# Small parameters of a fused four-layer block: packed on the way in, loaded in place, and moved off the first norm

**Profile.** How to read it: one execution, slowest core, us unless ns; L and a number is a source line. 1 busy time by engine, 2 the same in 40 slices (tenths; PEclk the granted TensorE clock), 3 DMA queues, 4 the chain that set the end, 5 groups by cost and what they waited for, 6 DMA issues and landing times.

```text
span 2808.9 us, 47348 instructions
## 1 busy us (share of the span) xinstructions
PE 2599.7 (93%) x15959; PEld 2332.8 (83%) x15959; DVE 1797.4 (64%) x3387; ACT 1301.2 (46%) x1915; POOL 778.8 (28%) x786
## 2 busy tenths in 40 slices
PE   7779987899899988999999999779888999999998
PEld 5669875699799877899999998679787899999997
DVE  5668745678556998555555555557998555555555
ACT  4556544655444155444444444454165444444443
POOL 0200002100000201355555555130101355555554
PEclk9989998899999999999999999889999999999999
DMA  5135642256555412666666665414413566666664
GB/s 185 52 106 172 187 127 67 85 171 183 168 165 166 128 38 88 189 181 187 185 187 186 186 187 178 129 53 143 135 38 103 185 187 183 187 186 187 186 185 144
DMA packets 170078, 420.43 MB, mean 150 GB/s; under 512 B 13968, under 2 KB 66637, under 8 KB 169726
## 3 DMA queue, kind: packets, MB, share of 16 engines
q1 hardware_dynamic: 162894, 412.82, 48.4%
q10 hardware_dynamic: 7088, 6.33, 0.7%
HBM read 418.02 MB, written 1.08 MB: 149 GB/s over the span
## 4 chain that ended last, share of the span: by engine, by line
PE 76%; DVE 16%; issue 3%; ACT 2%; POOL 2%; DVEq 1%; SPq 0%; ACTq 0%; DMA 0%; POOLq 0%
PE PS L447 24%; PE PS L449 24%; PE PS L448 24%; DVE oh L1884 4%; DVE oh L1881 1%; POOL arena L1967 1%; DVE lo L1334 1%; DVE arena L1847 1%; DVE arena L1469 1%; DVE arena L1479 1%; DVE arena L1851 1%; DVEq L1884 1%; DVE arena L1781 1%; DVE arena L1785 1%; DVE arena L1782 1%
## 5 line engine op out<-in xcount | busy, mean ns | idle before, releaser
L1334 DVE TENSOR_TENSOR lo<-raw,hi 128x1024 fp32r<-128x1024 f32 x732 | 1007.7, 1381 | 779.7 <-ACT hi L908 778.0
L908 ACT ACTIVATE hi<-raw 128x1024 fp32r<-128x1024 f32 x732 | 765.8, 1054 | 503.1 <-PE PS L449 486.3
L447 PE MATMUL PS<-xh,hi 128*128 128x256 f32 x2784 | 791.7, 284 | 2.6 <-DVE xl L1382 2.6
L448 PE MATMUL PS<-xl,hi 128*128 128x256 f32 x2784 | 791.4, 284 | 0.0
L449 PE MATMUL PS<-xh,lo 128*128 128x256 f32 x2784 | 791.2, 284 | 0.0
L447 PEld LDWEIGHTS PS<-xh,hi 128*128 128x128 f32 x2784 | 537.6, 193 | 12.9 <-issue 4.1
L448 PEld LDWEIGHTS PS<-xl,hi 128*128 128x128 f32 x2784 | 537.8, 193 | 8.0
L449 PEld LDWEIGHTS PS<-xh,lo 128*128 128x128 f32 x2784 | 537.4, 193 | 0.0
L447 PE MATMUL PS<-hi,Ah 128*128 128x512 f32 x1024 | 404.0, 395 | 10.8 <-DVE lo L1334 7.1
L449 PE MATMUL PS<-hi,Al 128*128 128x512 f32 x1024 | 404.6, 395 | 0.0
L448 PE MATMUL PS<-lo,Ah 128*128 128x512 f32 x1024 | 404.2, 395 | 0.0
(11 more groups left out here) (222 smaller groups left out, 3007.2 us busy)
## 6 DMA issues: line engine op xcount, KB each, us to landing
raw<-in_peer_u SPq DMA_DIRECT2D x256, 512.0 KB, 3.6
raw<-in_peer_v SPq DMA_DIRECT2D x256, 512.0 KB, 4.4
raw<-in_ffn_w_up SPq DMA_DIRECT2D x88, 512.0 KB, 3.6
raw<-in_ffn_w_down SPq DMA_DIRECT2D x44, 512.0 KB, 4.2
raw<-in_peer_w_q SPq DMA_DIRECT2D x32, 512.0 KB, 4.4
raw<-in_da_w_qkv SPq DMA_DIRECT2D x24, 512.0 KB, 3.9
raw<-in_conv_w_in SPq DMA_DIRECT2D x24, 512.0 KB, 3.6
raw<-in_attn_w_qkv SPq DMA_DIRECT2D x12, 512.0 KB, 4.3
```

The lines of the kernel that those rows point to most:

```text
L447: pe.matmul(o, ah, bh, start=start, stop=False)
L448: pe.matmul(o, ah, bl, start=False, stop=False)
L908: cp.activation(hi[:, s, 0:size], raw[:, s, 0:size], ACT.Copy).then_inc(hi_made, 1)
L1334: V.tensor_tensor(lo[:, s, 0:size], raw[:, s, 0:size], hi[:, s, 0:size].bitcast(F32), ALU.subtract).then_inc(lo_made, 1)
```

**Old kernel.**

- median of 3 runs (lowest, highest): 2805.05 us (2804.94, 2809.26)
- the profiled execution, its span: 2810.7 us, 2808.9 us
- PE busy: 2599.7 us, 93%
- DVE busy: 1797.4 us, 64%
- ACT busy: 1301.2 us, 46%
- chain that ended last: PE 76%, DVE 16%, issue 3%, ACT 2%, POOL 2%
- low split L1334, high split L908, mean of one: 1381 ns, 1054 ns
- granted TensorE clock, 12 to 20 us; 20 to 24 us: 1.00; 0.79 of 2.4 GHz

**Computes.**

```python
def first_block(x, ...):
    for i in range(DEPTH):                    # DEPTH = 2
        h = rms_norm(x, attn_norm_g[i])       # norm gain, one value for each of 1024 features
        x = x + (diff_attention(h, ...) if i % N_MIXERS == 0 else mla_attention(h, ...))
        h = rms_norm(x, ffn_norm_g[i])
        x = x + conv_ffn(h, ffn_w_up[i], ffn_conv_w[i], ffn_conv_b[i], ffn_w_down[i])
    return rms_norm(x, final_norm_g)
# diff_attention starts with qkv = h @ w_qkv (1024 x 3072); its lambda comes from da_lam_q1, k1, q2, k2
# second_block: the fourth layer's attention adds bias = rel_bias[_t5_bucket(rel)] to its scores
```

**Patch.**

`kernel()` lays gains, taps and the convolution bias out as one array of 128 x 445, and lambda's four rows and the sinks as one row. The first is loaded straight into `pT`, so the row tiles, their five turns on TensorE and the copy out of PSUM go. x comes in two transfers, each norm half waiting for its own; the identity is loaded apart from the other constants. SyncE issues x (two), the identity and the columns, and then the weights; seven other loads are issued by ScalarE. A table of ScalarE is asked for ahead of the first square. High and low split of the first weight block stand in front of the split of the turned x. The product of the bias table goes behind the second group of the first weight product on TensorE; its copy and its store follow later too. Two tiles lie elsewhere in the arena.

```diff
-            pe.wait_ge(params_in, 16 * N_PARAMS)
-            pe.wait_ge(S("params_more"), 32)
-            pe.wait_ge(S("rows_in"), 6 * 16)
-            b = aux("params", [(S("params_turned"), 1)])
-            pe.transpose(PS[:, b, 0:N_ROWS], rowsA[0:N_ROWS, :], ident[0:N_ROWS, 0:N_ROWS])
-            for k in range(4):
-                i = pe.transpose(PS[:, b, N_ROWS + 88 * k:N_ROWS + 88 * (k + 1)], rowsB[0:88, k, :], ident[0:88, 0:88])
-            i.then_inc(aux_full, 1)
-            b = aux("rel", [(S("rel_table"), 1)])
-            pe.matmul(PS[0:GQA_H, b, :], relv[0:BUCKETS + 1, :], hotv[0:BUCKETS + 1, :],
-                      start=True, stop=True).then_inc(aux_full, 1)
...
+            pe.wait_ge(S("ident_in"), 16)
             norm("n0")
             B, G0 = plan["da_qkv"]
             for g in range(2):
                 rows_group(B + 4 * g, G0 + g, [2] * 4, 512)
+            pe.wait_ge(params_in, 16 * N_PARAMS)
+            b = aux("rel", [(S("rel_table"), 1)])
+            pe.matmul(PS[0:GQA_H, b, :], relv[0:BUCKETS + 1, :], hotv[0:BUCKETS + 1, :],
+                      start=True, stop=True).then_inc(aux_full, 1)
...
 # ScalarE, norm(): the first norm
-                if not adds:
-                    act.wait_ge(S("x_in"), 16)
-                if adds:
-                    cp.activation(small[:, 58:59], ss[:, 4:5], ACT.Sqrt)
+                if not adds:
+                    act.wait_ge(S("set_up"), 1)
+                cp.activation(small[:, 58:59], ss[:, 4:5], ACT.Sqrt)
                 for q, (t, w) in enumerate(quarters):
                     if adds:
                         act.wait_ge(x_new, adds - 3 + q)
+                    elif q % 2 == 0:
+                        act.wait_ge(S(f"x_in{t}"), 16)
...
 # ScalarE, main
+            load(con[:, P:], consts[:, P:])
+            load(lamv, laid_rows[:, 0:4 * DA_DH].rearrange("o (k d) -> o k d", d=DA_DH).to_broadcast([P, 4, DA_DH]))
+            load(sinks, laid_rows[:, 4 * DA_DH:].to_broadcast([P, GQA_H]))
+            load(subg, I["da_subln_g"].rearrange("l (p o) -> p (l o)", o=1))
+            load(hotv[0:BUCKETS + 1, :], hot[:, 0:512])
+            load(relv[0:BUCKETS, :], I["rel_bias_2"])
+            load(relv[BUCKETS:BUCKETS + 1, :], hot[BUCKETS:BUCKETS + 1, 512:])
             norm("n0")
-            act.wait_ge(S("params_turned"), 1)
+            splits_to(1)
+            act.wait_ge(S("columns_in"), 16)
             turned("n0", G_ATTN)
...
 # VectorE, main
             norm("n0")
-            link(V.tensor_copy(pT[:, :], PS[:, b, 0:N_COLS]))
...
+            splits_to(1)
+            dve.wait_ge(S("columns_in"), 16)
             turned("n0", G_ATTN)
...
             splits_to(3)
+            dve.wait_ge(params_in, 16 * N_PARAMS)
             link(V.tensor_tensor(lamp, lamv[:, 0:2, :], lamv[:, 2:4, :], ALU.mult))
...
                 qkv_copy(g)
+                if g == 1:
+                    dve.wait_ge(aux_full, aux_at["rel"])
+                    V.tensor_scalar(dsb[0:GQA_H, :], PS[0:GQA_H, 4 + (aux_at["rel"] - 1) % 4, :], 0.25, None,
+                                    ALU.mult).then_inc(S("rel_table"), 1)
...
 # SyncE
+            for t in range(TT):
+                sp.dma_start(X[:, t, :], I["x"][0][t * P:(t + 1) * P, :]).then_inc(S(f"x_in{t}"), 16)
+                if t == 0:
+                    sp.dma_start(con[:, 0:P], consts[:, 0:P]).then_inc(S("ident_in"), 16)
+            sp.dma_start(pT[:, :], laid_columns).then_inc(S("columns_in"), 16)
```

More of the change, by code:

```diff
@@ L104, with program @@
 KEPT = LEAD - 2
-def program(nc, I, consts, hot, out):
+def program(nc, I, consts, hot, laid_columns, laid_rows, out):
     plan = {}
@@ L257, in program @@
         XS = view(30720, TT, D)
-        rowsA = view(0, P)
-        rowsB = view(128, 4, P)
         lamv = view(1024, 4, DA_DH)
         lamp = view(1024 + 256, 2, DA_DH)
-        hotv = view(3072, 512)
-        relv = view(3600, GQA_H)
+        hotv = view(29000, 512)
+        relv = view(29600, GQA_H)
         dsb = view(28000, 512)
@@ L411, in program @@
         aux_at, aux_bank = {}, {}
-        N_PARAMS = 16
+        N_PARAMS = 7
         block = ctx.enter_context(nc.Block())
@@ L1024, in after, with load @@
                 act.wait_ge(split_used, B)
+            def load(dst, src):
+                act.dma_start(dst, src).then_inc(params_in, 16)
+            load(con[:, P:], consts[:, P:])
[5 more added lines that the diff above has]
+            load(relv[BUCKETS:BUCKETS + 1, :], hot[BUCKETS:BUCKETS + 1, 512:])
             norm("n0")
-            act.wait_ge(S("params_turned"), 1)
+            splits_to(1)
+            act.wait_ge(S("columns_in"), 16)
             turned("n0", G_ATTN)
-            act.wait_ge(S("rel_table"), 1)
-            act.dma_start(dtab, dsb[0:GQA_H, :]).then_inc(S("table_out"), 16)
             B, G0 = plan["da_qkv"]
@@ L1054, in _ @@
             nxt[0] = B + 24
+            act.wait_ge(S("rel_table"), 1)
+            act.dma_start(dtab, dsb[0:GQA_H, :]).then_inc(S("table_out"), 16)
             attention(da)
@@ L1549, in attention @@
                 V.tensor_copy(rstd[:, 4:5], rstd[:, 0:1]).then_inc(S(f"{nm}_o_made2"), 2)
+            link(V.memset(minus1, -1.0))
+            V.memset(ss, 1.0).then_inc(S("set_up"), 1)
             norm("n0")
-            dve.wait_ge(params_in, 16 * N_PARAMS)
-            dve.wait_ge(aux_full, aux_at["params"])
-            b = 4 + (aux_at["params"] - 1) % 4
-            link(V.tensor_copy(pT[:, :], PS[:, b, 0:N_COLS]))
[L1557 to L1560, removed]
+            splits_to(1)
+            dve.wait_ge(S("columns_in"), 16)
             turned("n0", G_ATTN)
@@ L1578, in _ @@
             exp_small(lam_sum, lamt[:, 0:2], lamt[:, 2:4].bitcast(mybir.dt.int32), lamt[:, 4:6], lamt[:, 6:8])
-            link(V.memset(minus1, -1.0))
             link(V.tensor_scalar(sinks, sinks, 0.25, None, ALU.mult))
@@ L2178 @@
         "ffn_norm_g_2", "peer_w_q_2", "peer_subkeys_2", "peer_u_2", "peer_v_2", "final_norm_g_2"]
+_COLUMNS = ["attn_norm_g", "ffn_norm_g", "mla_q_norm_g", "mla_kv_norm_g", "conv_norm_g_2", "attn_norm_g_2", "ffn_norm_g_2",
+            "conv_w_2", "ffn_conv_w", "ffn_conv_b"]
+_ROWS = ["da_lam_q1", "da_lam_q2", "da_lam_k1", "da_lam_k2", "attn_sink_2"]
 def kernel(**inputs):
@@ L2187 @@
     for name in _INS:
+        if name in _COLUMNS or name in _ROWS:
+            continue
         a = np.asarray(inputs[name])
@@ L2195 @@
         I[name] = nc.dram_tensor("in_" + name, a.shape, mybir.dt.from_np(a.dtype), kind="ExternalInput").ap()
+    columns = [np.asarray(inputs[name]).reshape(-1, P) for name in _COLUMNS[:-2]]
+    for l in range(2):
+        columns += [np.asarray(inputs[name])[l].reshape(-1, P) for name in _COLUMNS[-2:]]
+    rows = [np.asarray(inputs[name]).reshape(1, -1) for name in _ROWS]
+    laid = []
+    for name, a in (("laid_columns", np.concatenate(columns).T), ("laid_rows", np.concatenate(rows, axis=1))):
+        arrays[name] = np.ascontiguousarray(a)
+        laid.append(nc.dram_tensor(name, a.shape, F32, kind="ExternalInput").ap())
     packed, hot = shape_constants()
@@ L2200 @@
     out = nc.dram_tensor("out", (1, T, D), F32, kind="ExternalOutput").ap()
-    program(nc, I, c, h, out)
+    program(nc, I, c, h, laid[0], laid[1], out)
     r = run_bass_kernel_spmd(nc, [arrays], core_ids=[0])
```

**Estimate beforehand.** TensorE's wait and front work bound the start, then VectorE until 38.4 us, then a full TensorE. 6.4 + 1.2 = 7.6 us gained, 1.9 back, leaves 5.7; expected 2799.7 us, range 2796.5 to 2804.

**After the run.** About level: a run takes 0.14% less time than it did.

| | before | after |
|---|---|---|
| median of 20 runs (lowest, highest) | 2809.37 us (2803.16, 2812.19) | 2804.97 us (2799.17, 2807.40) |
| ratio, 95% interval | | 0.9986 (0.9980 to 0.9993): 0.14% less, which is some 4 us (between 2 and 5.6) |
| the profiled execution, its span | 2810.7 us, 2808.9 us | 2802.68 us, 2800.9 us |
| PE busy; DVE busy; ACT busy | 2599.7; 1797.4; 1301.2 us | 2594.8; 1796.5; 1299.3 us |
| second half of x scaled (ACT L936 / L925 ends) | 12.60 us | 12.34 us |

The three runs given at first for the kernel before had a median of 2805.05 us; over 20 runs it is 2809.37 us. One kernel's executions spread over 9 us, more than the change moves, and those of the kernel before lie in two clusters: 7 of the 20 between 2803.16 and 2806.52 us, 13 between 2808.28 and 2812.19. Two of the three first runs fell into the lower one.

A forecast was written before the change was run, and what follows sets the result against it.

The forecast's parts named there:

- The change acts in the first 40 us, and what follows only shifts.: Start of the kernel, up to the first product: the change acts within 40 us; everything later should only shift.
- x's halves land at 4.5 and 6.5 us, and scaling ends at 10.8 instead of 12.6.: Loading and norm of x: halves land about 4.5 and 6.5 us; table load ahead of squares, scaling ends near 10.8.
- a little: Loading of x: ScalarE's loads slow its landing only slightly; second half still at 6.5 us.
- The low splits of x end at 16.3 us, and one weight split fewer follows, for 7.6 us in all.: VectorE before the second group: low splits of x end about 16.3, not 22.71; group opens 7.6 us sooner.
- The first term: VectorE, low splits of turned x: they end at about 16.3 us, not 22.71, gaining 6.4 us.
- The second: VectorE, behind the low splits of x: one weight split fewer, so the second group opens 1.2 us sooner still.
- The bias product costs 1.9 us on a full TensorE.: TensorE in the first product: the moved bias product no longer runs beside other waits, giving 1.9 us back.
- With one chance in four the clock falls in the gap before the second group, for 2.5 us.: TensorE, some 3 us gap before the second group: clock may fall, losing about 2.5 us; chance one in four.
- The predicted time, 2799.7 us with a range up to 2804.: Whole kernel: 2799.7 us expected, range 2796.5 to 2804 us.
- The forecast ratio, 0.19% less: Whole kernel: 0.19% less time; chances 0.47 faster by over 0.2%, 0.49 within 0.2%, 0.04 slower.

**Why the prediction was right in direction and wrong in its figure.**

The main cause of the gain is that nothing stands in front of the turning of x on TensorE any more. Before, TensorE waited until 12.45 us for the last small load, turned the parameters, made the bias table, and turned x from 16.13 us on, when VectorE had copied that product out of its bank, though x was scaled at 12.60. With the columns loaded in place and the bias product moved, and apart from the fewer small loads all else as before, x was turned at its scaling and the first product ended at 89.25 instead of 93.18 us. That is 3.9 of the 5.1 us by which the whole change ended it earlier (88.11). One part alone brought half: with the columns in place alone it ended at 91.17 us, because TensorE then waited until 11.4 us for the bias table's rows and ran that product first. The bias product moved alone, with the parameters still turned on TensorE, was not run. The order of the splits is worth another 0.8 us (without it the product ended at 88.90 us), and 0.35 us are left to x in two transfers, the early table load, the loads on ScalarE's queue and the still earlier weights together.

Step by step:

- *The change acts in the first 40 us, and what follows only shifts.* Right for the cause. The first product ended 5.07 us earlier, and the timed runs have 0.14% less, 2 to 5.6 us. But later stretches don't repeat between executions: the one from the first product's end to ScalarE's third table load behind it took 108.88 and 105.74 us in two profiles of the unchanged kernel.
- *x's halves land at 4.5 and 6.5 us, and scaling ends at 10.8 instead of 12.6.* This step failed. The second half landed at about 8.34 us and the scaling ended at 12.34, so the norm's end came 0.3 us earlier, not 1.8. The early table load did leave the chain: before, it stood between the squares of the two halves, which began again at 8.34 us. But now they began at 8.37, since x landed late. From landing to the end of the scaling it is 4.0 us, near the 4.3 that the prediction allows; the landing is what it had wrong. It put ScalarE's loads down as slowing x "a little". With those loads issued later by SyncE, behind four weight blocks, x's second half landed at 7.12 us and the scaling ended at 11.11: they cost 1.2 of the 1.8 us, and the other 0.6 stay open. The Trainium skill, "DMA: Bandwidth & Descriptors", section "Queues, rings and completion order", says that a DMA engine takes turns among the queues that have work for it; by that, loads on a second queue take a share away from x, and the landing at 8.34 us with them and 7.12 without agrees.
- *The low splits of x end at 16.3 us, and one weight split fewer follows, for 7.6 us in all.* The mechanism was right. The first term is off by the step before: the low splits ended at 17.68 us, 5.0 us earlier than before, where 6.4 was forecast. The second holds: from there to the opening of the second group it is 15.73 us before and 14.48 after, 1.25 less where 1.2 was forecast. Together the group opened 6.28 us earlier. Reordering the splits is worth less than that term by itself, 0.8 us, since without the split in front the low splits of x ended at 17.31 us.
- *The bias product costs 1.9 us on a full TensorE.* Over-sized. Its 1.89 us were read in front, where TensorE had just begun to work; behind the second group, with the clock at 1.00 and TensorE full, it is 0.96 us in the chain. From the opening of the second group to the end of the product it is 54.74 us before and 55.95 after, so the whole move costs 1.2 us there; with only the bias product put back in front it is 54.77. The Trainium skill, "TensorE: Matmul & The Clock Gate", section "What's actually happening", says that an idle array stands at the low level, 1.2 GHz, and activity releases it; the halved time of one product agrees. The gain at the opening was put 1.3 us too high and this cost 0.7 us too high; the two misses cancel in part, by luck, and left 5.07 us where 5.7 was forecast.
- *With one chance in four the clock falls in the gap before the second group, for 2.5 us.* In the profile after, it didn't: the wait was there (2.78 us; 1.84 of 4 us busy between 30 and 34 us), and the clock stayed at 1.00. With ScalarE's seven small loads issued late by SyncE it did fall: the same 2.78 us of waiting, a clock of 0.57 between 31 and 35 us, and 1.6 us lost. With the bias product back in front the waits were 1.77 and 2.77 us, and it stayed at 1.00. So such a gap can bring the fall, but doesn't settle it; one profile of each kernel can't say how often it comes.
- *The predicted time, 2799.7 us with a range up to 2804.* Outside: 2804.97 us, 5.3 us more. Most of that, 4.3 us, is the base it stood on: 2805.05 us was the median of three runs, two of which happened to fall into the lower of two clusters, and 20 runs give 2809.37. The other 0.95 us is the gain, 4.4 us by the medians where about 5.35 was put down. (The sum gives 5.7 us, and 2805.05 less that is 2799.35; what the other 0.35 us stand for is not said.) The forecast ratio, 0.19% less, lies inside the measured interval (0.07 to 0.20% less), at its edge.

What stays open: the renumbering of TensorE's auxiliary banks behind the first norm was not tried by itself. The kernels with and without the change show much the same two lengths of the stretch behind the first product (105.4 to 105.7 and 108.2 to 109.0 us), so nothing asks for it. Nor is it shown why the clock fell in one of three kernels with a gap of 2.8 us.

**What to carry to other kernels.**

Work that only a later stage needs costs its length, and the wait for its own operands, where it stands in front of the first dependent chain. Taking out a part of what stands there leaves the wait for the other part's load: 2.0 us for one part, 3.9 for both. Look for what ends each wait in the order of the engine's instructions, and count the loads that share the wires with the one tensor that everything needs. When VectorE, not TensorE, opens the next stage, starting TensorE earlier only makes a gap longer, and the clock may take some of the gain back, as it did in one of three kernels here.

Where the gain is some microseconds and executions spread over nine, compare milestones in the profiles, and don't let an absolute forecast rest on three runs.

**What the hardware showed that was not expected.**

Two executions of one kernel differ by 3.1 us between the end of the first product (93 us) and ScalarE's third table load behind it (about 200 us), with mean clocks of 0.86 and 0.90 from 90 to 210 us; nothing in the program differs. The Trainium skill, "TensorE: Matmul & The Clock Gate", section "What's actually happening", reports that the number of slow matmuls at a kernel's start varies from run to run of the same kernel; the two profiles agree, with 0.57 and 0.77 as the clock from 24 to 30 us.

The clock that the profile gives can't be read alone at the start of an execution. After the change it shows 1.00 from 12 to 20 us, but the matmuls of the first group start 0.43 us apart there, as they did before the change from 24.5 to 28.8 us, in a stretch (24 to 30 us) whose row has 0.57, and 0.23 us apart later. By this spacing the clock was at its low level. The 1.00 given for the kernel before from 12 to 20 us is not to be relied on either: its bias product took 1.89 us there, against 0.96 us later. These lines, of the timeline after, show both spacings:

```profile
18.21 0.63 PE L446 MATMUL PS<-lo,xh 128*128 128x512 f32 x1
...
18.64 0.63 PE L447 MATMUL PS<-hi,xl 128*128 128x512 f32 x1
...
22.74 0.39 PE L445 MATMUL PS<-hi,xh 128*128 128x512 f32 x1
...
22.97 0.39 PE L446 MATMUL PS<-lo,xh 128*128 128x512 f32 x1
```

The issue of the same transfer (the 33 rows of the bucket table) took 0.38 us on SyncE's queue before, and 0.99 us on ScalarE's after, while SyncE was issuing too. Why it grew was not tested.
